# Latent attention of two fused blocks: heads and probabilities turned by block transposes and transfers, and one TensorE visit a pair of heads

### Which function is being tuned?

```python
q = (rms_norm(c_q, q_norm_g) @ w_uq).reshape(b, s, MLA_HEADS, QK_NOPE + QK_ROPE)   # 128 + 64
q_nope = rms_norm(q[..., :QK_NOPE], qn_nope_g)
q_rope = apply_rope(rms_norm(q[..., QK_NOPE:], qn_rope_g), cos, sin)
kv = (rms_norm(c_kv, kv_norm_g) @ w_ukv).reshape(b, s, MLA_HEADS, QK_NOPE + V_HEAD)
k_nope, v = rms_norm(kv[..., :QK_NOPE], kn_nope_g), kv[..., QK_NOPE:]
sc = q_nope . k_nope + q_rope . k_rope
p = softmax(where(allowed, sc * scale, -inf))
o = p @ v                                  # then o * silu(mla_z), then @ w_mla_out
```

### What does the change do?

The heads and the probabilities are no longer transposed on TensorE. VectorE turns the heads of a pair (1280 elements a partition) by 32 by 32 blocks into `stage`, GpSimd moves the blocks in 16 transfers of 32 rows, and ScalarE copies the result into `qnT`, `knT` and `qrT` (`take_heads`). The same is done to the exponentials (768 elements a partition; `mla_sums`, `move_probs`, `mla_take_probs`). GpSimd's order is heads of pair p, then probabilities of pair p-1. TensorE makes one visit a pair, between `ukv`'s granules and the background granules: values of pair p-2, then scores of pair p-1. The last values and scores stand between granules of the first two `gm` chunks. `kvv` gets two buffers. On ScalarE `take_heads(p-1)` and `mla_take_probs(p-2)` stand ahead of a pair's first splits and of uq's evacuation; in pair 7 `take_heads(7)` and `mla_take_probs(6)` stand ahead of `W.ahead(4)`. Both parts of the convolution split move into pair 0.

Two smaller edits: `low_final(2)` is moved behind the first low half of the next chunk and behind five small operations, with ScalarE's splits arranged to match; and the turns of `qb` and `kb` move from the evacuation of `qb` and `kb` to those of `kb` and of the second `vb` chunk.

```diff
-MLA_BACK = ((3, 2, 2, 1), (4, 3, 3, 2))
+MLA_BACK = ((3, 2, 3), (4, 4, 4))
...
+        heads = area(0, 5)
...
+        heads_rows = heads.rearrange("p (q m) -> p q m", q=4)
+        heads_turn = heads.rearrange("p (q x c) -> p x q c", q=4, c=32)
+        heads_squares = stage[:].rearrange("p z n -> p (z n)")[:, 0:1280].rearrange("p (b m) -> p b m", b=4)
...
+        kvv = [area(9 + 2 * k, 2).rearrange("p (t n) -> p t n", t=T) for k in range(2)]
...
+        mla_scores, mla_probs = work[:, 0:768], work[:, 1280:2048]
+        probs_squares = stage[:].rearrange("p z n -> p (z n)")[:, 1280:2048].rearrange("p (b m) -> p b m", b=4)
+        probs_rows = mla_scores.rearrange("p (q m) -> p q m", q=4)
+        probs_turn = mla_scores.rearrange("p (q x c) -> p x q c", q=4, c=32)
...
+            def move_probs(p):
+                pool.wait_ge(probs_turned, p + 1)
+                for b in range(4):
+                    for q in range(4):
+                        pool.dma_start(probs_rows[32 * b:32 * b + 32, q], probs_squares[32 * q:32 * q + 32, b]).then_inc(probs_moved[p % 2], 16)
+            for p in range(8):
+                pool.wait_ge(heads_turned, p + 1)
+                for b in range(4):
+                    for q in range(4):
+                        pool.dma_start(heads_rows[32 * b:32 * b + 32, q], heads_squares[32 * q:32 * q + 32, b]).then_inc(heads_moved[p % 2], 16)
+                if p:
+                    move_probs(p - 1)
+            move_probs(7)
...
-                background(*others)
-                back(ks[0])
-
-                def fill(bk, s):
-                    for h in range(2):
-                        for t in range(T):
-                            last = tr(bk[:, (2 * h + t) * P:(2 * h + t + 1) * P], s[:, t * 256 + h * P:t * 256 + (h + 1) * P])
-                    return last
-                unit(fill)
...
-                unit(lambda b, s: turn_four(b, s, 2))
-                back(ks[1])
...
+            def mla_scores_of(p):
+                pe.wait_ge(heads_taken, p + 1)
+                need(pe, unit_free, U.at(-2))
...
-                back(ks[2])
-                for h in range(2):
-                    def fill(bk, s, h=h):
-                        for k in range(3):
-                            last = tr(bk[:, k * P:(k + 1) * P], work[:, h * 384 + k * P:h * 384 + (k + 1) * P])
-                        return last
-                    unit(fill)
-                back(ks[3])
...
+            def mla_values(p):
                 def fill(bk, s):
                     for h in range(2):
                         for t in range(T):
                             o = bk[:, t * 256 + h * DV:t * 256 + (h + 1) * DV]
                             for k in range(t + 1):
-                                last = mm(o, work[:, 1024 + h * 384 + (t + k) * P:1024 + h * 384 + (t + k + 1) * P],
-                                          kvv[:, k, h * DV:(h + 1) * DV], start=(k == 0), stop=(k == t))
+                                last = mm(o, mla_probs[:, h * 384 + (t + k) * P:h * 384 + (t + k + 1) * P],
+                                          kvv[p % 2][:, k, h * DV:(h + 1) * DV], start=(k == 0), stop=(k == t))
                     return last
-                unit(fill, taken=True)
+                pe.wait_ge(probs_taken, p + 1)
+                unit(fill)
+
+            def mla_pair(p, uq, ukv, *others):
+                ks = MLA_BACK[p % 2]
+                chunk(uq)
+                chunk(ukv)
+                if p == 1:
+                    late.append("conv_out")
+                background(*others)
+                if p > 1:
+                    mla_values(p - 2)
+                if p:
+                    mla_scores_of(p - 1)
+                for k in ks:
+                    back(k)
...
-            for _ in range(4):
+                mla_pair(2 * k, *chunks[o:o + 3])
+                mla_pair(2 * k + 1, *chunks[o + 3:o + 7])
+
+            c = next_one("gm")
+            need(pe, acc_free[C.slot(2)], C.rounds(2))
+            for g in range(c.grans):
+                if g == 1:
+                    mla_values(6)
+                    mla_scores_of(7)
+                granule(c, g, C.slot(2))
+            C.n += 1
+            c = next_one("gm")
+            need(pe, acc_free[C.slot(2)], C.rounds(2))
+            for g in range(c.grans):
+                if g == 4:
+                    mla_values(7)
+                granule(c, g, C.slot(2))
+            C.n += 1
+            for _ in range(2):
...
-            W.some(1)
+            W.ahead(2)
             for k in (2, 3):
                 act.wait_ge(act_req, W.R.at(1))
                 act.wait_ge(fin_moved[k % 2], 512)
                 high_scaled("A", as_turn(fin_to[k]), 4 * k, GCOL["norm_final_g"] + 4 * k)
-                W.ahead(4)
+                W.ahead(3 if k == 2 else 4)
...
+            def take_heads(p):
+                act.wait_ge(heads_moved[p % 2], 256 * (p // 2 + 1))
+                for dst, x, g in ((qnT, 0, "mla_qn_nope_g_2"), (knT, 4, "mla_kn_nope_g_2")):
+                    act.activation(dst.rearrange("p h (t q c) -> p (h t) q c", t=T, c=32), heads_turn[:, x:x + 4], ACT.Copy,
+                                   scale=gcol[:, GCOL[g]:GCOL[g] + 1])
+                act.activation(qrT.rearrange("p (t q c) -> p t q c", t=T, c=32), heads_turn[:, 8:10], ACT.Copy).then_inc(heads_taken, 1)
+                act.wait_ge(heads_taken, p + 1)
...
+            def mla_take_probs(p):
+                act.wait_ge(probs_moved[p % 2], 256 * (p // 2 + 1))
+                act.activation(mla_probs.rearrange("p (x q c) -> p x q c", q=4, c=32), probs_turn, ACT.Copy).then_inc(probs_taken, 1)
+                act.wait_ge(probs_taken, p + 1)
+
+            def mla_pair(p):
...
+                if p:
+                    take_heads(p - 1)
+                if p > 1:
+                    mla_take_probs(p - 2)
+                W.background(1 + p % 2, False, 2)
+                act.wait_ge(w_used, W.E.next(uq.grans))
+                a = acc[W.C.slot(2)]
+                a4 = a[:, :, 0:384].rearrange("p t (h n) -> p t h n", h=2)
+                act.activation(q_squares, a[:, :, 0:384], ACT.Square)
+                act.activation(heads_q, a4[:, :, :, 0:DN], ACT.Copy)
+                act.activation(rope_q, a4[:, :, :, DN:DN + DR], ACT.Copy).then_inc(release(uq), 1)
...
+                W.back(1)
+                act.wait_ge(w_used, W.E.next(ukv.grans))
...
+                W.back(1)
+                if p:
+                    mla_exps()
+                W.back(ks[0] - 2)
+                if p == 0:
+                    conv_split(1, (0,))
+                W.back(ks[1])
+                if p == 0:
+                    conv_split(1, (1,))
+                W.back(ks[2])
+                if p == 7:
+                    take_heads(7)
+                    mla_take_probs(6)
                 W.ahead(4)
                 W.back_end()
-                skip_units(1)
-            for i in range(2):
-                for pr in range(4):
-                    mla_pair(i, pr)
-                    if (i, pr) == (0, 0):
-                        conv_split(1, (0,))
+            for p in range(8):
+                mla_pair(p)
+            skip_units(1)
+            mla_exps()
...
-                if c.name in ("qb", "kb"):
-                    z = ("qb", "kb").index(c.name)
-                    turn_tiles(halves[z], into).then_inc(key_b_turned, 1)
-                    dve.wait_ge(key_b_turned, z + 1)
+                if c.name == "kb":
+                    turn_tiles(halves[0], qb).then_inc(key_b_turned, 1)
+                    dve.wait_ge(key_b_turned, 1)
+                if into is vb_second:
+                    turn_tiles(halves[1], kb).then_inc(key_b_turned, 1)
+                    dve.wait_ge(key_b_turned, 2)
...
-            low_final(2)
             W.ahead(1)
             CP(r_final, sm[:, 4:6]).then_inc(step, 1)
             dve.wait_ge(step, V.next())
@@ -2494,6 +2553,7 @@
 
             for h2 in range(2):
                 if h2 == 0:
+                    low_final(2)
...
+            def mla_sums(p):
+                dve.wait_ge(unit_src, SRC.at())
+                dve.transpose(probs_squares.rearrange("p b (x c) -> p b x c", c=32),
+                              mla_scores.rearrange("p (x b c) -> p b x c", b=4, c=32)).then_inc(probs_turned, 1)
+                dve.wait_ge(probs_turned, p + 1)
...
+                if p > 1:
+                    mla_product(p - 2)
+                if p:
+                    mla_score()
+                W.back(1)
+                W.back(1)
...
+                dve.transpose(heads_squares.rearrange("p b (x c) -> p b x c", c=32),
+                              heads.rearrange("p (x b c) -> p b x c", b=4, c=32)).then_inc(heads_turned, 1)
+                dve.wait_ge(heads_turned, p + 1)
+                W.back(ks[0] - 2)
+                if p:
+                    mla_sums(p - 1)
+                if p == 0:
```

(84 more changed lines are left out.)

91 lines of the change are left out of this document (24 added, 67 removed).

### What did one profiled run look like?

The page is one execution under the profiler, slowest core; times in us unless marked ns, Lnnn a source line. Parts: engine busy times, 40 slices in busy tenths (PEclk is TensorE's granted clock), DMA queues, the critical chain, the costliest instruction groups (busy, mean ns, idle before and its releaser), DMA issues.

```text
span 2485.0 us, 29515 instructions
## 1 busy us (share of the span) xinstructions
PE 2471.3 (99%) x11218; PEld 2036.8 (82%) x11218; DVE 1573.0 (63%) x2156; ACT 1135.9 (46%) x1440; POOL 408.1 (16%) x804
## 2 busy tenths in 40 slices
PE   9999999999999999999999999999999999999999
PEld 7777878888888888888888878888888888888887
DVE  6766675477666555557656765567667767665664
ACT  5444434444444444443555544434445555545443
POOL 1210020055324221112002111002121000013130
PEclk9999999999999999999999999999999999999999
DMA  9755456586766666666556655566665555467674
GB/s 276 226 183 154 162 178 195 193 259 212 225 212 215 215 207 202 202 210 212 195 187 222 208 180 180 173 185 203 208 207 176 172 169 173 150 193 217 201 224 134
DMA packets 260670, 490.60 MB, mean 197 GB/s; under 512 B 32106, under 2 KB 39440, under 8 KB 260144
## 3 DMA queue, kind: packets, MB, share of 16 engines
q1 hardware_dynamic: 233712, 458.37, 58.1%
q0 software_dynamic: 25600, 26.27, 3.7%
q10 hardware_dynamic: 1216, 4.07, 0.5%
HBM read 459.90 MB, written 2.49 MB: 186 GB/s over the span
## 4 chain that ended last, share of the span: by engine, by line
PE 96%; DVE 2%; ACT 1%; issue 1%; DMA 0%; POOL 0%; SPq 0%; ACTq 0%; DVEq 0%
PE acc L622 28%; PE acc L624 27%; PE acc L623 27%; PE banks L892 2%; PE banks L891 2%; PE banks L890 2%; PE acc L891 2%; PE acc L892 2%; PE acc L890 2%; PE banks L705 1%; PE banks L1049 0%; PE banks L1026 0%; DVE w_lo L1671 0%; POOL arena L553 0%; PE banks L956 0%
## 5 line engine op out<-in xcount | busy, mean ns | idle before, releaser
L1671 DVE TENSOR_TENSOR w_lo<-raw,w_hi 128x1024 fp32r<-128x1024 f32 x864 | 1039.8, 1219 | 750.6 <-ACT w_hi L1190 737.2
L1190 ACT ACTIVATE w_hi<-raw 128x1024 fp32r<-128x1024 f32 x864 | 904.2, 1055 | 1115.3 <-PE acc L624 1007.7
L622 PE MATMUL acc<-w_hi,x_hi_A 128*128 128x512 f32 x1880 | 741.6, 394 | 3.3 <-DVE w_lo L1671 3.3
L624 PE MATMUL acc<-w_hi,x_lo_A 128*128 128x512 f32 x1880 | 733.1, 390 | 0.0
L623 PE MATMUL acc<-w_lo,x_hi_A 128*128 128x512 f32 x1880 | 732.3, 390 | 0.0
L622 PE MATMUL acc<-w_hi,x_hi_B 128*128 128x512 f32 (+1 forms) x1216 | 471.6, 388 | 0.1
L624 PE MATMUL acc<-w_hi,x_lo_B 128*128 128x512 f32 (+1 forms) x1216 | 469.9, 386 | 0.0
L623 PE MATMUL acc<-w_lo,x_hi_B 128*128 128x512 f32 (+1 forms) x1216 | 469.8, 386 | 0.0
L622 PEld LDWEIGHTS acc<-w_hi,x_hi_A 128*128 128x128 f32 x1880 | 353.5, 188 | 86.2 <-issue 12.9
L624 PEld LDWEIGHTS acc<-w_hi,x_lo_A 128*128 128x128 f32 x1880 | 353.1, 188 | 74.8
L623 PEld LDWEIGHTS acc<-w_lo,x_hi_A 128*128 128x128 f32 x1880 | 353.6, 188 | 71.7 <-issue 0.2
(11 more groups left out here) (287 smaller groups left out, 1458.7 us busy)
## 6 DMA issues: line engine op xcount, KB each, us to landing
raw<-in_w_in_dram SPq DMA_DIRECT2D x376, 512.0 KB, 4.4
raw<-in_w_ffn_gate_dram SPq DMA_DIRECT2D x88, 512.0 KB, 3.6
raw<-in_w_ffn_up_dram SPq DMA_DIRECT2D x88, 512.0 KB, 4.1
raw<-in_w_ffn_down_dram SPq DMA_DIRECT2D x88, 512.0 KB, 4.3
raw<-in_w_out_dram SPq DMA_DIRECT2D x32, 512.0 KB, 5.5
raw<-in_w_mem_kv_dram SPq DMA_DIRECT2D x32, 512.0 KB, 4.2
raw<-in_w_mla_out_dram SPq DMA_DIRECT2D x32, 512.0 KB, 5.0
raw<-in_w_o_dram SPq DMA_DIRECT2D x32, 512.0 KB, 4.6
```

The lines of the kernel that those rows point to most:

```text
L622: mm(o, xh, hi[:, k, :], start=(kt == first_k), stop=False)
L624: last = mm(o, xl, hi[:, k, :], start=False, stop=(kt == (last_k or c.kts) - 1))
L1190: ins = act.activation(w_hi[:, s, 0:n], raw[:, r, 0:n], ACT.Copy)
L1671: ins = dve.tensor_tensor(w_lo[:, s, 0:n], raw[:, r, 0:n], w_hi32[:, s, 0:n], ALU.subtract)
```

### What were the times without the change?

| | |
|---|---|
| time, median of 3 runs | 2486.38 us (2484.13 to 2486.76) |
| the profiled execution, its own time | 2486.83 us |
| its span, first to last instruction | 2485.0 us |
| TensorE busy | 2471.3 us, 99% |
| VectorE busy | 1573.0 us, 63% |
| ScalarE busy | 1135.9 us, 46% |
| GpSimd busy | 408.1 us, 16% |
| mean granted clock of TensorE | 0.999 |

### Did it help?

The kernel needs nearly the same time, 0.29% more.

The changed kernel takes 2493.56 us (median of 8 runs, 2491.20 to 2495.43) against 2486.36 before (8 runs): a ratio of 1.0029, 95% interval 1.0020 to 1.0038. It is slower, by 7 us; I had 2496 and a range of 2475 to 2507. The profiled execution's span is 2492.6 us, 7.6 more than before.

The account below looks back on a forecast made before the run. TensorE, busy 99%, was taken to bound the kernel. From 2486.8 us, less 14.6 of TensorE work, plus 25.9 of waits, less 2.0 for smaller edits, came 2496.1; range 2475 to 2507, chance of slower .50.

Parts of the forecast that it names:

- Taken from TensorE: Latent stage: head and probability transposes go, 14.0 us over eight pairs, and one visit saves .6; 14.6 us off.
- T: Time from the first of a pair's 32 GpSimd issues to the last landing: 20.4 us taken, 17.4 and 22.8 kept.
- the hold: GpSimd's queue waits at the second batch's sixth transfer until the first batch has landed: 1.15 us in the forecast.
- The waits at the visits: Visits of pairs 3, 5 and 7 each wait 2.9 us for late probabilities, 20.4 less 17.45.
- The waits behind them: After late visits, TensorE waits for low halves 2.0 us, then 1.9, since ScalarE and VectorE are held.
- a rival: TensorE's clock may fall after each stand, four times 1.6; following waits absorb most of three: up to 2 to 6 us.
- gm's granule: After pair 7 ScalarE waits for heads 7 and probabilities 6 before gm's high halves: TensorE waits 4.1 us.
- pair 0: Both convolution splits come between VectorE's low halves in pair 0: TensorE waits 1.4 us.
- its clock at 1440: Near 1440 us a shorter stand gains 1.4 and may spare 1.6 of half-speed clock; 2.0 us taken, bounds .8 and 2.4.
- the moved key turns: Moving two key turns shifts 1.3 us of VectorE among slack: nothing, at worst .8 us each way.
- Rivals: Transfers in time with shrunk waits, 2472 to 2481, chance .26; saving eaten by waits, 2484 to 2491, .24; slower still, 2506.1.
- The fit of the Trainium skill: 2.0 us plus bytes over 436e3 a transfer, 2.1 us here: 17.8 us for the 32 transfers, nearly nothing waiting.

Follow-up runs that it names:

- the final norm's edit: The kernel before with only the move of the final norm's third part behind the low half: 2484.47 us, ratio .9997.
- 12 transfers a batch and the leads first: Changed kernel, ScalarE copying blocks that stay on their partitions, first two high halves ahead of its waits for heads and probabilities: 2473.57 us, ratio .9954.
- the leads first: Changed kernel with the first two high halves of a pair's background, and of gm after pair 7, ahead of ScalarE's waits: 2494.69 us, ratio 1.0038.
- half of the heads' transfers: Changed kernel with 8 of the 16 transfers of each pair's heads left out: 2474.23 us, ratio .9955.
- the probabilities first: Changed kernel with probabilities turned after the k group, moved by GpSimd ahead of the heads and taken first by ScalarE: 2488.34 us, ratio 1.0015.
- the final norm's edit undone: Changed kernel with only the move of the final norm's third part undone: 2493.64 us, ratio 1.0035.
- both changes of order together: Changed kernel with probabilities ahead of heads and the first two high halves ahead of ScalarE's waits: 2480.44 us, ratio .9979.

### Why was the prediction right?

- **Taken from TensorE.** I had 14.6 us; it was 13.4. The visit takes 3.59 us where I had 3.5. The size shows between two runs whose clock stayed up, the kernel before with the final norm's edit (first line) and the changed kernel with 12 transfers a batch and the leads first (second): 2470.0 - 2456.6 us. The row was the right scale, not the 35 us that I had estimated from the Trainium skill's figure for one transpose ("TensorE: Matmul & The Clock Gate", Part 4: PE-mode transpose).

```profile
PE 2470.0 (99%) x11218; PEld 2036.2 (82%) x11218; DVE 1572.6 (63%) x2156; ACT 1136.0 (46%) x1440; POOL 408.3 (16%) x804
...
PE 2456.6 (99%) x11090; PEld 2021.0 (82%) x11090; DVE 1590.9 (64%) x2172; ACT 1160.7 (47%) x1504; POOL 502.0 (20%) x996
```

- **T.** I took 20.4; pair 2 has 2001.4 - 1980.2 = 21.2. The queue began 12.3 us after the visit, where I had 13.0, so the probabilities were in place 34.3 us after it, as in my sum. That is luck in part, for both terms of T beyond the issues were wrong: the hold is 4.15 us, not 1.15, and the last landing 1.2, not 3.6. I used one median for both batches; in fact the heads' transfers ran beside the weights, and the last probabilities' beside almost nothing, since ScalarE was held. The two trade against each other: what T has beyond the issues is 5.6 us here, where I had 4.75, 4.9 with half of the heads' transfers, 6.5 with the probabilities first and 7.9 with the leads first. The prediction also calls the two batches of the earlier trace rows the only ones back to back. That is wrong: GpSimd's timeline before has another two from 2274.62 on, with a hold of 1.99 and the last issue's end 17.9 us after the first, nearer to what I took:

```profile
2282.66 2.45 POOL L546 DMA_DIRECT2D arena<-etmp  x5
2287.10 5.37 POOL L546 DMA_DIRECT2D arena<-etmp  x11 [1.99 <-issue]
```

- **The waits at the visits**: 7.3 us in three, 2.4 each, where I had 2.9.
- **The waits behind them.** I had 2.0 and 1.9 a pair. The second came, 1.1 in each of the three (1.14 in the row of pair 3). The first came in pair 7 only, 1.59: in pairs 3 and 5 the clock fell, the visit took 1.6 and 1.7 us longer, and VectorE caught up meanwhile. The run with the final norm's edit undone bears this out. There the clock fell in pairs 3 and 7 (.51 and .52 over 3.4 us) and not in 5 (1.00), and the first wait is there in pair 5 alone:

```profile
2100.73 0.50 PE L644 MATMUL acc<-w_hi,x_hi_A 128*128 128x512 f32 x1 [1.59 <-DVE w_lo L1727]
```

That the waits absorb the clock stood in a rival; I should have put it into the sum. gm's granule stood 4.24 us, where I had 4.1; pair 0 .46, where I had 1.4.
- **The sum.** The spans differ by 7.6 us, and the runs add up to it. TensorE has 13.4 us less work; its clock at 1440 gives back 1.3 (2471.3 - 2470.0); the fallen clock in the stage and in gm, with the slower first matmuls behind the stands, costs 6.2 (2462.8 - 2456.6); and it is idle 29.8 us instead of 13.7: -13.4 - 1.3 + 6.2 + 16.1 = 7.6. Of the 16.1, the waits of the stage and of gm are 7.3 + 9.7 against .5 before, and at 1440 it stands .6 less. So my waits, 25.9, were 9 us too long, and the clock, at nothing in my sum, was 6 too short: that 2496 came so near is partly luck. For the moved key turns, which no run tried alone, TensorE shows no new stand.
- **Rivals.** The fit of the Trainium skill ("DMA: Bandwidth & Descriptors", Anatomy of one DMA — SWDGE (gpsimd) path), 2.1 us a transfer by my estimate, would have had the transfers nearly in time; the trace has a median of 5.8 from issue to landing for five heads' transfers of 40 KB from 1986 on and 2.0 for the 16 probabilities' of 24 KB:

```profile
work<-stage POOLq DMA_DIRECT2D x16, 24.0 KB, 2.0
arena<-stage POOLq DMA_DIRECT2D x5, 40.0 KB, 5.8
```

### What carries over to other kernels?

Work taken off the busiest engine is a gain only if its substitute is done within the interval that its consumer leaves: count the transfers ahead of what it needs in the same queue, their issue time, and what the hold and the last landing add (5 to 8 us here). An engine that waits in its list hands on its whole list's lateness, so put what doesn't depend on the wait ahead of it; that gained nothing here while the last landing itself was late. Fewer transfers (the blocks that don't change partitions need none) gave alone (.9971) as much as both changes of order together (.9979), and with the leads first the most (.9954).

### What did the runs show of the hardware?

In the changed kernel GpSimd stood 3.8 to 5.7 us at the sixth transfer of the second batch of 16, behind 16 of 40 KB. With the 16 of 24 KB first it stood .8 to 1.8 there, with 8 ahead of 16 never over .3, and with 12 and 12 up to 1.3 at the tenth, in odd pairs. Sixteen transfers on ScalarE's queue held ScalarE 10.2 us, .64 each, more than GpSimd's .49. With stands of 2.3 to 4.2 us the clock was at 1.2 GHz for 3.4 us in three cases of four, with those of 5.0 to 5.2 (the leads first) for 6.8. It fell after one of 1.84 us (the final norm undone) and not after one of 2.31 (pair 7): what decides that was not tried.
